# The sample's attention work one phase earlier in an inference step on eight cores

## The chip, the cores and the metric

The kernel runs on all 8 cores of one Trainium2 chip. Every core runs the same program on its own share of the work, and what is measured is the time of the slowest core, in microseconds (us) on the device. The engines of a core are TensorE (PE in the rows, its weight loads PEld), VectorE (DVE), ScalarE (ACT), GpSimd (POOL) and SyncE (SP, which here issues DMA transfers in order from one queue).

## The reference

One inference step of a decoder with two layers, for one prompt of 1024 rows and for 8 samples of one row each, all in float32. Layer 0 projects each row into queries, keys and values of two groups of 8 heads of 64. Group A attends with a forget bias; its sample has 8 pages of 128 cached keys and values. Group B attends over strided windows; its sample reads 3 sets of rows (strides 1, 4, 16) from a stored state. Layer 1 mixes positions in chunks. Each layer ends in a gated feed-forward part. Cut to what the change touches, for one sample:

```python
ka_past = cache_a_k[li, page_table]            # 8 pages of 128 keys
oa = fox_attention(qa, concat(ka_past, ka), concat(va_past, va), c_q, c, pos, pos_k)
idx = (pos_q - first_pos) - dil * j            # dil = 1, 4, 16; j = 0..128
s = einsum(q, take(concat(state_b_k, kb), idx)) * SCALE
ob = sum over dil of softmax-weighted take(concat(state_b_v, vb), idx)
xs = xs + concat(oa, ob) @ w_out
```

So for each group the sample needs products of its query with the past keys, their sum per head, a maximum over all keys, exponentials, a sum, and the values weighted with them.

## The kernel before

Each core takes one block of 128 prompt rows as queries, all 1024 rows as keys (rotated so that its own block stands last), and one sample. The program has these stages, on the clock of the profiled execution: projection A to about 118 us, attention A to about 166, the rest of projection B to 279, attention B to 321, and the layers (output projection, layer 1, feed-forward parts) to the end.

**A projection** is 17 projections of one tile on TensorE: 0 to 7 the keys of 8 blocks (key tiles), 8 the own query, 9 to 16 the values. Each is 24 matmuls of 512 columns: float32 is split into a high and a low half, so each of 8 pieces of a weight takes high weight with high rows (L373), high with low rows (L374), low with high rows (L377). The weights come in 24 units of 512 KB through 4 raw slots; ScalarE writes each unit's high half (`high`, L298), GpSimd the low half (`low`, L305, two instructions of 512 columns), VectorE those of units 0, 1, 3, 21 and 23. A group's units 0 to 11 or 12 to 23 serve keys, own query, values in fours: for B the own query uses 16 to 19, the values 20 to 23. Projections 0 and 1 of B run inside attention A.

**Items.** A projected key or query tile becomes an item: ScalarE squares it (L713), VectorE sums the squares (L529), ScalarE takes a root (L719), VectorE scales (L539, for some also a gain, L544) and rotates it (the last instruction is L561, which counts up `z_done`), TensorE transposes it two projections later (L407), ScalarE keeps it. In group B the order of items on VectorE is key items 0 to 7, the sample's key, the own query, the sample's query. The sample's own projection is made by VectorE: `gemv` accumulates one unit times the sample's row in two instructions (L492, L495), TensorE sums over partitions into bank MISC.

**The sample** of group A: GpSimd gathers 8 key pages (`key_gathers`), multiplies each with the sample's query (`pages_pool`, L1058), VectorE sums each product per head (`page_scores`, L1127). TensorE then runs four small steps between its projections, each in bank MISC: "bias" (L1015, L1016, forget sums), "max" (a transpose of the maxima, L1019), "all" (the maximum to all partitions, L1022), "sum" (L1025); between them VectorE and ScalarE work (L1149 and behind). VectorE multiplies weights into the value pages (`page_values`, L1177) and GpSimd adds them. The sample of group B does the same with the state, in attention B: the loads of `sample_loads` and all that follows wait for the end of projection B, since `kB`, `vB` and `q_b` lie where the projection's rows lie.

**What sets the order.** It is written out by hand: each engine's program calls the functions in turn, and engines wait for each other by semaphores with constant counts. Three tables place the sample's steps on TensorE: `SAMPLE_HALF_WAY` (inside a projection), `SAMPLE_AFTER` (behind one; CH is 8) and `SAMPLE_HEADS` (in attention B, behind a head). SP's queue is strictly in order: a load that waits holds all behind it.

**Attention** goes by pairs of heads: TensorE makes scores (L853), VectorE adds a bias and, with ScalarE's exponentials, normalises (L926, writes `S`), TensorE transposes the weights (L865) and multiplies values (L881).

**The layers** are 164 units of 512 KB in 16 slots: 4 raw ones, then the memory of 6 high and 6 low halves, with 81 or more matmuls in a run on TensorE. The loads of slots 4 to 15 (`load_layer`) wait until the projection has used that half for the last time (`w_used`).

Of the kernel before, what the change touches and what calls it, by code (L numbers as in the profile page):

```python
# [38 lines left out]
SLOTS = RAW + 2 * RING  # L39
UNIT = 1024  # L40
# [54 lines left out]
def build(nc, a):  # L95
    with ExitStack() as ctx:
# [103 lines left out]
        kB = at("kB", x_memory + 36 * K1, [P, 3, DH])  # L200
        vB = at("vB", x_memory + 42 * K1, [P, 3, DH])
        q_b = at("q_b", x_memory + 48 * K1, [P, DH])
# [207 lines left out]
        def project_pe(pe, g):  # L410
# [3 lines left out]
            for t in range(CH):  # L414
                if g == 0 or t >= 2:
                    project(pe, g, t)
                if t >= 2:
                    z_transposes(pe, g, t - 2)
            if g == 0:
# [3 lines left out]
            z_transposes(pe, g, CH - 2)  # L423
            if g == 0:
# [5 lines left out]
            z_transposes(pe, g, Q_OWN)  # L430
            for x in range(CH + 3, 2 * CH + 1):
# [207 lines left out]
        def project_dve(dve, st, g):  # L639
# [8 lines left out]
            for t in range(CH):  # L648
# [11 lines left out]
                elif t < 6:  # L660
                    gemv(dve, 16 + t)
            if g == 0:
# [10 lines left out]
            if g == 1:  # L673
                gemv(dve, 22)
# [67 lines left out]
        def project_act(act, g):  # L742
# [57 lines left out]
            item_store(act, g, Q_SAMPLE)  # L800
            for t in range(2, CH):
# [20 lines left out]
                if t == 4 and g == 1:  # L822
                    sample_act(act, 0)
# [11 lines left out]
        def scores(pe, heads_of_pair):  # L835

            for n in heads_of_pair:
# [3 lines left out]
                if h == 0:  # L841
                    pe.wait_ge(z_kept, (g + 1) * (CH + 1))
                    if g == 0:
# [45 lines left out]
        def attention_pe(pe, g):  # L889

            n0, n1 = g * HEADS, (g + 1) * HEADS
            for n in range(n0, n1):
# [11 lines left out]
                if n in SAMPLE_HEADS:  # L904
                    sample_pe(pe, *SAMPLE_HEADS[n])
# [39 lines left out]
        def attention_dve(dve, st, g):  # L945
# [3 lines left out]
            if g == 1:  # L949
                state_zeros(dve)  # L950
            for n in range(n0, n1):
                weights_normalised(dve, n)
                if n == HEADS + 3:
                    sample_all_max(dve, st, 1)
                if n == HEADS + 4:
                    sample_less_max(dve, 1)
# [3 lines left out]
                if n == HEADS + 1:  # L960
                    state_scores(dve, st)
                if n == HEADS + 5:
                    sample_weights(dve, st, 1)
# [25 lines left out]
        def attention_act(act, g):  # L989
            n0, n1 = g * HEADS, (g + 1) * HEADS  # L990
            for n in range(n0, n1, 2):
                if n > n0:
                    output_kept(act, g, (n - 2 - n0) // 2)
                for k in (n, n + 1):
                    weights_kept(act, k, 0)
                    weights_kept(act, k, 1)
                    if k == HEADS + 4:
                        sample_act(act, 1)
# [6 lines left out]
        SAMPLE_HALF_WAY = {CH + 5: ("max", 0), CH + 6: ("sum", 0)}  # L1005
        SAMPLE_AFTER = {CH + 4: ("bias", 0), CH + 5: ("all", 0)}
        SAMPLE_HEADS = {HEADS + 2: ("max", 1), HEADS + 3: ("all", 1), HEADS + 4: ("sum", 1)}

        def sample_pe(pe, step, g):

            if step == "bias":
                pe.wait_ge(lfs_done, 1)
                pe.wait_ge(vs_kept, 2)
                flat = lambda x: x[:, :, :].rearrange("p g h -> p (g h)")
                nc.tensor.matmul(ps[:, MISC, 0:64], ustrict[:, :], flat(lfp), start=True, stop=False)  # L1015
                nc.tensor.matmul(ps[:, MISC, 0:64], ones[:, :], flat(lfs), start=False, stop=True).then_inc(sm_ps, 1)  # L1016
            if step == "max":
                pe.wait_ge(sm_dve, 4 * g + 1)
                nc.tensor.matmul(ps[0:HEADS, MISC, 64:64 + P], smx[g][:, :], ident[:, :], start=True, stop=True).then_inc(sm_ps, 1)  # L1019
            if step == "all":  # L1020
                pe.wait_ge(sm_dve, 4 * g + 2)
                nc.tensor.matmul(ps[:, MISC, 320:328], ones[0:HEADS, :], sdm[g][:, :], start=True, stop=True).then_inc(sm_ps, 1)  # L1022
# [729 lines left out]
```

## Time and profile before

| | before |
|---|---|
| time, median of 3 runs | 626.45 us (625.53 to 638.29) |
| the profiled execution's own time | 625.71 us |
| its span, slowest core (core 0) | 623.9 us |
| spans of all cores | 611.6 to 623.9 us |
| PE busy | 579.4 us, 93% |
| PEld busy | 516.1 us, 83% |
| DVE busy | 239.1 us, 38% |
| ACT busy | 170.8 us, 27% |
| POOL busy | 121.7 us, 19% |

The time is that of a whole execution; the span is from the first to the last instruction of a core, and the rows below count from its start. Busy shares are averages over stages that are limited in different ways, so what counts for a change is what TensorE waits for in the stage concerned. PEclk is the granted clock of TensorE, as a share of its full speed.

### The profile page before, as it was taken

How to read it: one execution, taken by the hardware profiler on the slowest of the kernel's cores; microseconds unless marked ns; L12 is line 12 of the kernel's file. 1: busy time of each engine (PE TensorE's matmuls, PEld its weight loads, DVE VectorE, ACT ScalarE, POOL GpSimd, SP SyncE). 2: the span in 40 equal slices, each digit the busy share in tenths (PEclk: the TensorE clock that was granted, in tenths of full speed). 3: DMA queues.
4: the chain of work that ended last, by engine and by line, in shares of the span. 5: the costliest groups of instructions: out<-in, count | busy, mean ns of one | idle time of the engine just before them, and what ended most of it. 6: DMA issues, size and time to landing. Idle time of an engine off the chain costs nothing.

```text
span 623.9 us, 9857 instructions; the slowest of 8 cores (611.6 to 623.9 us)
## 1 busy us (share of the span) xinstructions
PE 579.4 (93%) x4130; PEld 516.1 (83%) x4130; DVE 239.1 (38%) x483; ACT 170.8 (27%) x330; POOL 121.7 (19%) x113
## 2 busy tenths in 40 slices
PE   3897997999899998886799999999999999999997
PEld 2685786776688876664589999999999999999997
DVE  3677674615428488495701221110014221111000
ACT  4766615238422423223612000000034020000000
POOL 1003553005642382472321000000010010000000
PEclk9899898999999999998979999999999999999999
DMA  8684221424324033409918899999888888889740
GB/s 238 214 271 133 103 81 33 136 89 158 112 79 142 32 121 98 140 6 209 341 48 258 271 326 308 326 361 327 304 281 271 258 299 287 292 296 304 201 134 19
DMA packets 39659, 123.32 MB, mean 198 GB/s; under 512 B 7840, under 2 KB 9000, under 8 KB 39614
## 3 DMA queue, kind: packets, MB, share of 16 engines
q1 hardware_dynamic: 37042, 116.77, 58.2%
q0 software_dynamic: 1536, 4.23, 2.2%
q10 hardware_dynamic: 1036, 1.68, 0.8%
q8 instruction: 33, 0.54, 0.4%
q14 instruction: 12, 0.10, 0.0%
HBM read 121.04 MB, written 1.63 MB: 197 GB/s over the span
## 4 chain that ended last, share of the span: by engine, by line
PE 72%; DVE 10%; ACT 7%; DMA 6%; issue 3%; POOL 1%; SPq 1%; ACTq 0%; DVEq 0%; POOLq 0%
PE ps L1269 47%; PE ps L377 6%; PE ps L373 6%; PE ps L374 6%; DMA raw<-in_w_in 3%; ACT Xh L703 2%; DVE Xl L477 2%; PE ps L865 2%; PE ps L885 2%; DMA kB<-in_state_b_k 1%; DVE zss L529 1%; DVE acc L495 1%; PE ps L853 1%; ACT Wh L298 1%; DMA bias<-c_dram 1%
## 5 line engine op out<-in xcount | busy, mean ns | idle before, releaser
L1269 PE MATMUL ps<-XS,slot 128*128 128x129 f32 x1792 | 202.0, 275 | 0.0
L1269 PEld LDWEIGHTS ps<-XS,slot 128*128 128x128 f32 x1792 | 201.0, 192 | 0.0
L373 PE MATMUL ps<-Wh,Xh 128*128 128x512 f32 x272 | 113.8, 418 | 16.9 <-ACT Wh L298 9.9
L377 PE MATMUL ps<-Wl,Xh 128*128 128x512 f32 x272 | 109.2, 401 | 1.7 <-POOL Wl L305 1.6
L374 PE MATMUL ps<-Wh,Xl 128*128 128x512 f32 x272 | 108.5, 399 | 0.0
L1269 PE MATMUL ps<-HS,slot 128*128 128x129 f32 x704 | 79.1, 275 | 0.0
L1269 PEld LDWEIGHTS ps<-HS,slot 128*128 128x128 f32 x704 | 78.9, 192 | 0.0
L373 PEld LDWEIGHTS ps<-Wh,Xh 128*128 128x128 f32 x272 | 52.8, 194 | 31.0 <-issue 18.0
L305 POOL TENSOR_TENSOR Wl<-raw,Wh 128x512 fp32r<-128x512 f32 x38 | 50.3, 1351 | 104.2 <-ACT Wh L298 104.2
L377 PEld LDWEIGHTS ps<-Wl,Xh 128*128 128x128 f32 x272 | 52.5, 193 | 15.5 <-POOL Wl L305 2.4
L374 PEld LDWEIGHTS ps<-Wh,Xl 128*128 128x128 f32 x272 | 53.0, 195 | 11.4 <-issue 1.2
L1430 DVE TENSOR_TENSOR sum<-ps,rstd 128x516 f32<-128x516 f32 x26 | 18.1, 695 | 109.4 <-PE ps L1269 109.3
L1355 ACT ACTIVATE gate<-sum 128x258 f32<-128x258 f32 x22 | 9.2, 419 | 137.1 <-DVE sum L1430 137.1
L1413 DVE TENSOR_TENSOR xT<-ps,xT 128x516 f32<-128x516 f32 x8 | 5.6, 696 | 105.5 <-PE ps L1269 105.5
L1496 POOL TENSOR_TENSOR sqT<-sqT 128x258 f32<-128x258 f32 x6 | 3.9, 643 | 181.0 <-ACT sqT L1350 181.0
L495 DVE SCALAR_TENSOR_TENSOR acc<-raw,xs_n,acc 128x512 f32<-128x512 f32 x42 | 33.4, 795 | 1.3
L865 PEld LDWEIGHTS ps<-first_consts,S 128*128 128x128 f32 x128 | 16.5, 160 | 18.6 <-DVE S L926 14.8
L298 ACT ACTIVATE Wh<-raw 128x1024 fp32r<-128x1024 f32 x24 | 24.7, 1052 | 24.2 <-DMA raw<-in_w_in 17.8
L865 PE MATMUL ps<-first_consts,S 128*128 128x128 f32 x128 | 20.4, 311 | 11.7 <-DVE S L926 10.6
L529 DVE TENSOR_REDUCE zss<-zsq 128x8 f32<-128x512 f32 x22 | 15.0, 681 | 37.8 <-ACT zsq L713 37.8
L942 DVE CUSTOM_DVE_ANT_0 S<-ps,bias 128x1024 f32<-128x1024 f32 x16 | 19.2, 1222 | 25.1 <-PE ps L853 21.4
L980 ACT ACTIVATE PT<-ps 128x512 f32<-128x512 f32 x32 | 17.7, 595 | 29.9 <-PE ps L865 29.9
(214 smaller groups left out, 521.5 us busy)
## 6 DMA issues: line engine op xcount, KB each, us to landing
slot<-in_w_layers SPq DMA_DIRECT2D x164, 512.0 KB, 5.5
raw<-in_w_in SPq DMA_DIRECT2D x24, 512.0 KB, 4.3
xt_raw<-in_x_keys_t SPq DMA_DIRECT2D x8, 512.0 KB, 5.7
x_rows<-in_x_keys SPq DMA_DIRECT2D x8, 512.0 KB, 6.0
bias<-c_dram SPq DMA_DIRECT2D x8, 512.0 KB, 4.7
xT<-in_x_own_t SPq DMA_DIRECT2D x1, 516.0 KB, 9.5
out_k_prompt<-zt ACTq DMA_DIRECT2D x2, 256.0 KB, 2.9
out_v_prompt<-V ACTq DMA_DIRECT2D x2, 256.0 KB, 5.6
```

Source lines behind the costliest of these rows:

```text
L298: act.activation(Wh[n % RING][:, :], raw[n % RAW][:, :], ACT.Copy).then_inc(w_high, 1)
L305: ins = eng.tensor_tensor(Wl[n % RING][:, cols], raw[n % RAW][:, cols], Wh[n % RING][:, cols].bitcast(F32), ALU.subtract)
L373: nc.tensor.matmul(out, xh, h, start=k == 0, stop=False)
L374: nc.tensor.matmul(out, xl, h, start=False, stop=False)
L377: last = nc.tensor.matmul(out, xh, l, start=False, stop=k == KT - 1)
L495: ins = dve.scalar_tensor_tensor(acc[b % 2][:, :], rows, xs_n[:, kt:kt + 1], acc[b % 2][:, :], ALU.mult, ALU.add)
L529: dve.tensor_reduce(zss[:, :], zsq[:, :].rearrange("p (h e) -> p h e", h=HEADS), AX, ALU.add).then_inc(z_sum, 1)
L865: ins = nc.tensor.transpose(ps[:, ZBANK + t // 4, t % 4 * P:(t % 4 + 1) * P], S[n % 3][:, t * P:(t + 1) * P], ident[:, :])
L942: dve.tensor_tensor_reduce(S[n % 3][:, :], src, bias[n % 2 if g == 0 else 0][:, :], -SCALE, 3.0e38, ALU.add, ALU.min, smax[:, n % 3, 0:1]) ...
L980: act.activation(PT[n % 2][:, 4 * half:4 * half + 4, :], ps[:, ZBANK + half, :].rearrange("p (t q) -> p t q", t=4), ACT.Copy).then_inc(pt_ ...
L1269: last = nc.tensor.matmul(ps[:, bank + f, 0:TOK], slot[m % SLOTS][:, col:col + P], x[:, kt, :], start=kt == 0, stop=kt == g["last_kt"])
L1430: dve.tensor_tensor(sum4[c % 2][:, :, :], group_out(i), rstd[2 * norm][:, :].unsqueeze(1).to_broadcast([P, 4, TOK]), ALU.mult).then_inc(g_ ...
```

## The change

All edits move the sample's work to an earlier place; no arithmetic is added or left out.

1. *Page products.* GpSimd makes the eight products of the key pages (now `key_products`) ahead of low halves 18, 19, 20 and 22 instead of behind them, and product k waits for key item `PRODUCT_AFTER[k]` to be rotated. VectorE's reduces stand in pairs behind key items 4 to 7, its forget sums behind item 3, the maximum's preparation behind item 7.
2. *The sample's steps of A on TensorE* come earlier: "bias" behind projection 5, "max" behind 8, "all" behind 10, "sum" behind 11.
3. *The state.* `kB`, `q_b`, `vB` lie in four weight slots of the projection (`STATE_SLOTS`, 4, 5, 10, 11) that are free once unit 19 is used; SP loads the state behind unit 23 when projection 8 is done (`w_used` 20), the sample's query behind the third layer unit. Zeros, products, reduces, weights and values of B's sample now run in projection B; its "max" stands behind projection 13, "all" half way in 14, "sum" half way in 15, in bank 3 for A's steps and MISC for B's. The last three additions on GpSimd wait for the end of the projection.
4. *Layer loads.* Slots 4, 5 wait for the state's reduces, 10, 11 for the final addition.

Cut to its core:

```diff
+STATE_SLOTS = (RAW, RAW + 1, RAW + RING, RAW + RING + 1)
...
         def load_layer(sp, m):
...
                 sp.wait_ge(w_used, IN_UNITS - RING + (m - RAW) % RING + 1)
+                if m in STATE_SLOTS[:2]:
+                    sp.wait_ge(s_sum, PAGES + 3)
+                if m in STATE_SLOTS[2:]:
+                    sp.wait_ge(v_add, PAGES + 3)
...
         def project_dve(dve, st, g):
...
+                if g == 1 and t == 3:
+                    sample_forget(dve, st)
+                if g == 1 and t >= 4:
+                    page_scores(dve, (2 * t - 8, 2 * t - 7))
+                if g == 1 and t == CH - 1:
+                    sample_max(dve, st, 0)
...
             item_dve(dve, st, g, Q_OWN)
             if g == 1:
+                sample_all_max(dve, st, 0)
+                state_zeros(dve)
                 gemv(dve, 22)
                 gemv(dve, 23)
             item_dve(dve, st, g, Q_SAMPLE)
             own_score(dve, st, g)
             if g == 1:
-                sample_forget(dve, st)
-                page_scores(dve)
-                sample_max(dve, st, 0)
-                sample_all_max(dve, st, 0)
                 sample_less_max(dve, 0)
                 sample_weights(dve, st, 0)
                 page_values(dve)
+                state_scores(dve, st)
+                sample_all_max(dve, st, 1)
+                sample_less_max(dve, 1)
+                sample_weights(dve, st, 1)
...
-        SAMPLE_HALF_WAY = {CH + 5: ("max", 0), CH + 6: ("sum", 0)}
-        SAMPLE_AFTER = {CH + 4: ("bias", 0), CH + 5: ("all", 0)}
-        SAMPLE_HEADS = {HEADS + 2: ("max", 1), HEADS + 3: ("all", 1), HEADS + 4: ("sum", 1)}
+        PRODUCT_AFTER = (2, 3, 4, 4, 5, 5, 6, 6)
+        SAMPLE_HALF_WAY = {CH + 6: ("all", 1), CH + 7: ("sum", 1)}
+        SAMPLE_AFTER = {5: ("bias", 0), CH: ("max", 0), CH + 2: ("all", 0), CH + 3: ("sum", 0), CH + 5: ("max", 1)}
+        SAMPLE_BANKS = (XBANK + 1, MISC)
...
+        def key_products(pool):
             pool.wait_ge(q_in[0], 16)
             pool.wait_ge(kp_in, 16 * PAGES)
             for k in range(PAGES):
+                wait_done(pool, 1, PRODUCT_AFTER[k])
                 pool.tensor_tensor(pages[k][:, :], pages[k][:, :], q_a[:, :], ALU.mult).then_inc(s_prod, 1)
...
         def state_sums(pool):
...
+            pool.wait_ge(w_used, IN_UNITS)
             for k in (1, 2):
                 pool.wait_ge(v_prod, PAGES + 2 + k)
...
+            state_loads(sp)
-            for m in range(RAW):
+            for m in range(RAW - 1):
                 load_layer(sp, m)
+            for done in z_out:
+                sp.wait_ge(done, 32)
+                sp.dma_start(q_b[:, :], q_dram[1].partition_broadcast(P)).then_inc(q_in[1], 16)
+            load_layer(sp, RAW - 1)
...
@@ block.gpsimd
                     key_gathers(pool)
-            pages_pool(pool)
-            state_pool(pool)
+                    key_products(pool)
+            value_gathers(pool)
+            state_products(pool)
+            page_sums(pool)
+            state_sums(pool)
```

GpSimd's program behind the last gather of a key page (`page_157`), where the low halves of units 18, 19 and 20 (`Wl_99`, `Wl_100`, `Wl_101`) stand before:

```order
L1045 DMA page_157<-in_cache_a_k,row_of 128x512
L305 TENSOR_TENSOR Wl_99<-raw_91,Wh_93 128x512 [waits w_high]
L305 TENSOR_TENSOR Wl_99<-raw_91,Wh_93 128x512
L305 TENSOR_TENSOR Wl_100<-raw_92,Wh_94 128x512 [waits w_high]
L305 TENSOR_TENSOR Wl_100<-raw_92,Wh_94 128x512
...
L1058 TENSOR_TENSOR page_150<-page_150,q_a 128x512 [waits kp_in,q_in0]
```

and the same place after:

```order
L1057 DMA page_157<-in_cache_a_k,row_of 128x512
L1071 TENSOR_TENSOR page_150<-page_150,q_a 128x512 [waits z_done,kp_in,q_in0]
L1071 TENSOR_TENSOR page_151<-page_151,q_a 128x512 [waits z_done]
...
L1071 TENSOR_TENSOR page_157<-page_157,q_a 128x512 [waits z_done]
L306 TENSOR_TENSOR Wl_99<-raw_91,Wh_93 128x512 [waits w_high]
```

The eight products now stand ahead of the low halves, each with a wait for a rotated key item.

VectorE's program before, from the rotation of key item 6 (`zt_132`) over key item 7 (`zt_130`) to its low half 21 (`Wl_102`):

```order
L561 TENSOR_TENSOR zt_132<-rope_u,rope_w 128x8x16 [waits dve_step]
L529 TENSOR_REDUCE zss<-zsq 128x8 [waits z_sq]
...
L561 TENSOR_TENSOR zt_130<-rope_u,rope_w 128x8x16 [waits dve_step]
L305 TENSOR_TENSOR Wl_102<-raw_90,Wh_96 128x512 [waits w_high]
```

and after, where `sA` is the sample's scores and `smx_79` their maxima:

```order
L572 TENSOR_TENSOR zt_132<-rope_u,rope_w 128x8x16 [waits dve_step]
L1148 TENSOR_REDUCE sA<-page_154 128x8 [waits s_prod]
L1148 TENSOR_REDUCE sA<-page_155 128x8 [waits s_prod]
L540 TENSOR_REDUCE zss<-zsq 128x8 [waits z_sq]
...
L572 TENSOR_TENSOR zt_130<-rope_u,rope_w 128x8x16 [waits dve_step]
L1148 TENSOR_REDUCE sA<-page_156 128x8 [waits s_prod]
L1148 TENSOR_REDUCE sA<-page_157 128x8 [waits s_prod]
L1163 SCALAR_TENSOR_TENSOR sA<-sA,ps 128x64 [waits sm_ps,s_sum]
L1165 SCALAR_TENSOR_TENSOR sA<-sown_87,other_consts 128x8
L1166 TENSOR_TENSOR sA<-sA,lf 128x8 [waits dve_step]
L1170 TENSOR_REDUCE smx_79<-sA 128x8 [waits dve_step]
L306 TENSOR_TENSOR Wl_102<-raw_90,Wh_96 128x512 [waits w_high]
```

Page reduces, each waiting for GpSimd, and the preparation of the maximum now stand ahead of VectorE's low halves.

TensorE's program before, from the last matmul of projection 8 to the first matmuls of projection 9 (weight unit 20: `Wh_95`, `Wl_101`):

```order
L377 MATMUL ps<-Wl_100,Xh 128x512
L407 MATMUL ps<-first_consts,zt_132 128x128 [waits z_kept,z_done]
L407 MATMUL ps<-first_consts,zt_132 128x128 x3
L373 MATMUL ps<-Wh_95,Xh 128x512 [waits w_high,z_free]
L374 MATMUL ps<-Wh_95,Xl 128x512
L377 MATMUL ps<-Wl_101,Xh 128x512 [waits w_low_pool]
```

and after:

```order
L382 MATMUL ps<-Wl_100,Xh 128x512
L412 MATMUL ps<-first_consts,zt_132 128x128 [waits z_kept,z_done]
L412 MATMUL ps<-first_consts,zt_132 128x128 x3
L1031 MATMUL ps<-first_consts,smx_79 8x128 [waits sm_dve]
L378 MATMUL ps<-Wh_95,Xh 128x512 [waits w_high,z_free]
L379 MATMUL ps<-Wh_95,Xl 128x512
L382 MATMUL ps<-Wl_101,Xh 128x512 [waits w_low_pool]
```

The "max" step now stands ahead of projection 9 and waits for VectorE's maxima.

## Rows read from the trace of the kernel before

**Rows 1.** The page's head: span, instructions, spans of all cores.

```profile
span 623.9 us, 9857 instructions; the slowest of 8 cores (611.6 to 623.9 us)
```

**Rows 2.** Stretches of core 0: length, busy PE, PEld, DVE, ACT, POOL, then PEclk, DMA, GB/s.

```profile
180.00:279.00 99.00, 93.13 (x426) 73.12 (x420) 72.94 (x141) 29.92 (x52) 50.15 (x40) 1.00 0.30 96
279.00:321.00 42.00, 31.07 (x240) 23.27 (x240) 21.09 (x42) 18.59 (x37) 12.22 (x10) 0.84 0.68 207
321.00:624.00 303.00, 299.24 (x2676) 298.60 (x2676) 48.50 (x84) 31.86 (x56) 7.28 (x12) 1.00 0.82 266
```

**Rows 3.** Timeline of TensorE: start, us, operation, [idle before <- releaser].

```profile
222.13 0.48 PE L373 MATMUL ps<-Wh,Xh 128*128 128x512 f32 x1
...
226.96 0.50 PE L377 MATMUL ps<-Wl,Xh 128*128 128x512 f32 x1 [1.38 <-POOL Wl L305]
...
238.66 0.66 PE L407 MATMUL ps<-first_consts,zt 128*128 128x128 f32 x4 [2.36 <-DVE zt L561]
...
252.47 0.41 PE L1015 MATMUL ps<-lfp,other_consts 128*128 128x64 f32 x2 [1.34 <-ACT v_own_b L819]
...
259.44 0.50 PE L373 MATMUL ps<-Wh,Xh 128*128 128x512 f32 x1
...
281.38 1.97 PE L865 MATMUL ps<-first_consts,S 128*128 128x128 f32 x8 [2.24 <-DVE S L926]
...
295.01 1.95 PE L865 MATMUL ps<-first_consts,S 128*128 128x128 f32 x8 [3.74 <-DVE S L926]
...
318.40 1.31 PE L1033 MATMUL ps<-ones,acc 128*128 128x1 f32 x8
...
320.92 9.28 PE L1269 MATMUL ps<-AH,slot 128*128 128x129 f32 x81 [0.32 <-issue]
```

**Rows 4.** Timeline of TensorE in attention A: scores of two pairs in turn.

```profile
149.45 1.99 PE L853 MATMUL ps<-KTr,QT 64*128 64x512 f32 x8
...
156.10 1.99 PE L853 MATMUL ps<-KTr,QT 64*128 64x512 f32 x8
```

**Rows 5.** Timeline of VectorE: the start of key items 5, 6 and 7.

```profile
204.87 0.69 DVE L529 TENSOR_REDUCE zss<-zsq 128x8 f32<-128x512 f32 x1 [1.81 <-ACT zsq L713]
...
210.78 0.69 DVE L529 TENSOR_REDUCE zss<-zsq 128x8 f32<-128x512 f32 x1 [1.56 <-ACT zsq L713]
...
217.70 0.69 DVE L529 TENSOR_REDUCE zss<-zsq 128x8 f32<-128x512 f32 x1 [4.01 <-ACT zsq L713]
```

**Rows 6.** Timeline of VectorE and GpSimd: accumulations, page products, the sample's key item.

```profile
33.30 1.53 DVE L495 SCALAR_TENSOR_TENSOR acc<-raw,xs_n,acc 128x512 f32<-128x512 f32 x2
...
76.69 3.47 DVE L495 SCALAR_TENSOR_TENSOR acc<-raw,xs_n,acc 128x512 f32<-128x512 f32 x2
...
226.87 10.99 POOL L1058 TENSOR_TENSOR page<-page,q_a 128x512 f32<-128x512 f32 x8
...
227.37 0.67 DVE L529 TENSOR_REDUCE zss<-zsq 128x8 f32<-128x512 f32 x1
...
234.21 1.28 DVE L561 TENSOR_TENSOR zt<-rope_u,rope_w 128x128 f32<-128x128 f32 x1
```

**Rows 7.** Timeline of GpSimd: the low halves of units 18, 19 and 20.

```profile
213.41 8.14 POOL L305 TENSOR_TENSOR Wl<-raw,Wh 128x512 fp32r<-128x512 f32 x6 [22.45 <-ACT Wh L298]
```

**Rows 8.** Timeline of VectorE: the sample's work in projection B.

```profile
246.85 1.37 DVE L1111 TENSOR_TENSOR lfs<-lfs,lfp 128x8 f32<-128x8 f32 x7
...
248.15 4.83 DVE L1127 TENSOR_REDUCE sA<-page 128x8 f32<-128x512 f32 x8
...
253.75 0.29 DVE L1149 TENSOR_REDUCE smx<-sA 128x8 f32<-128x72 f32 x1
...
263.44 0.23 DVE L1168 TENSOR_REDUCE sl<-ps 128x8 f32<-128x72 f32 x1 [2.53 <-PE ps L1025]
...
264.21 10.40 DVE L1177 TENSOR_TENSOR page<-page,sA 128x512 f32<-128x512 f32 x8
...
274.54 1.79 DVE L1177 TENSOR_TENSOR vs_row<-vs_row,sA 1x512 f32<-1x512 f32 x1
```

More of the change, by code:

```diff
@@ L418, in project_pe @@
                     z_transposes(pe, g, t - 2)
+                if g == 1 and t in SAMPLE_AFTER:
+                    sample_pe(pe, *SAMPLE_AFTER[t])
             if g == 0:
@@ L821, in project_act @@
                     act.dma_start(a["v_sample"][g:g + 1], vs_row[g][:, :]).then_inc(vs_out[g], 16)
-                if t == 4 and g == 1:
-                    sample_act(act, 0)
+                if t == 5 and g == 1:
+                    sample_act(act, 1)
             act.wait_ge(v_kept, (g + 1) * CH)
@@ L1061, in pages_pool, with state_products, page_sums @@
                 page_gather(pool, k, a["cache_a_v"], vp_in)
+        def state_products(pool):
+            pool.wait_ge(q_in[1], 16)
+            pool.wait_ge(state_in[0], 16 * 3)
+            pool.wait_ge(b_zero, 2)
+            for k in range(3):
+                pool.tensor_tensor(kB[:, k, :], kB[:, k, :], q_b[:, :], ALU.mult).then_inc(s_prod, 1)
+        def page_sums(pool):
             pool.wait_ge(red_ps, 6)
@@ L1153, in sample_all_max @@
             dve.wait_ge(sm_ps, 2 + 3 * g)
-            st.then(dve.tensor_reduce(sm1[g][:, :], ps[0:HEADS, MISC, 64:64 + P], AX, ALU.max))
+            st.then(dve.tensor_reduce(sm1[g][:, :], ps[0:HEADS, SAMPLE_BANKS[g], 64:64 + P], AX, ALU.max))
             dve.tensor_scalar(sdm[g][:, :], ident[0:HEADS, 0:HEADS], sm1[g][:, 0:1], None, ALU.mult).then_inc(sm_dve, 1)
@@ L1160, in sample_less_max @@
             dve.wait_ge(sm_ps, 3 + 3 * g)
[L1161 removed]
+            dve.tensor_tensor(sS[g][:, :, :], sS[g][:, :, :], ps[:, SAMPLE_BANKS[g], 320:328].unsqueeze(1).to_broadcast([P, KEYS[g], HEADS]),
                               ALU.subtract).then_inc(sm_dve, 1)
@@ L1167, in sample_weights @@
             dve.wait_ge(sm_ps, 4 + 3 * g)
-            st.then(dve.tensor_reduce(sl[g][:, 0, :], ps[:, MISC, 336:336 + 8 * KEYS[g]].rearrange("p (k h) -> p h k", h=HEADS), AX, ALU.add))
+            st.then(dve.tensor_reduce(sl[g][:, 0, :], ps[:, SAMPLE_BANKS[g], 336:336 + 8 * KEYS[g]].rearrange("p (k h) -> p h k", h=HEADS), AX, ALU.add))
             st.then(dve.reciprocal(sl[g][:, 1, :], sl[g][:, 0, :]))
@@ L1571, in _ @@
                 load(sp, n)
-            for m in range(RAW):
+            state_loads(sp)
+            for m in range(RAW - 1):
                 load_layer(sp, m)
+            for done in z_out:
+                sp.wait_ge(done, 32)
+            with nc.allow_non_contiguous_dma("the sample's query, to every partition"):
+                sp.dma_start(q_b[:, :], q_dram[1].partition_broadcast(P)).then_inc(q_in[1], 16)
+            load_layer(sp, RAW - 1)
             sp.wait_ge(zt_ps, 2 * (CH + 1))
             sp.wait_ge(own_done, 2)
-            for done in z_out:
-                sp.wait_ge(done, 32)
             sp.dma_start(bias[0][:, :], a["c_dist"]).then_inc(bias_in[0], 16)
-            sample_loads(sp)
             N_SMALL = groups[1]["units"][-1] + SLOTS
```

69 lines of the change are left out of this document (28 added, 41 removed).

## The prediction

> **What bounds the kernel now.** The page first: core 0 is the slowest of eight [rows 1]; the profiled execution took 625.71 us, 0.74 under the median of the three runs shown, so the sum below is made against 625.71. Then the busy time by stage [rows 2]. The layers, from 321 us on, are TensorE without a gap: 299 of 303 us busy at clock 1.00, and nothing in the change touches them but the moment at which they start. Attention B is the worst stage: TensorE has 31.1 of 42 us and a mean granted clock of 0.84. Projection B has 93.1 of 99 us. Third, the timeline of TensorE with what ended each idle time [rows 3]: in projection B it waits 1.38 us for a low half made by GpSimd, 2.36 for the rotated own query, and 1.34 for a copy that frees bank MISC; in attention B the rows show 2.24 and 3.74 us for normalised weights, which VectorE makes in program order behind the sample's work. Projection B ends at 281.38 - 2.24 = 279.14, the layers start at 320.92. The change can therefore win in two places only, attention B (41.8 us) and the 5.1 us of waits in projection B, and what it puts into projection B must find room there.
>
> **Gain: attention B without the sample.** The same code ran clean in attention A: one pair of heads took 156.10 - 149.45 = 6.65 us [rows 4]. B needs three such pairs, 19.95; a last pair without new scores (1.99 long), 4.7; a wait of about 0.6 for that pair's first weights (an estimate between nothing and the 2.24 of [rows 3]); and the sample's columns up to the layers, 320.92 - 318.40 = 2.5 [rows 3]. That is 27.8 instead of 41.8: **-14.0 us**. Nothing of the state holds it up: its last three GpSimd additions start with the end of projection B and are asked for 25 us later.
>
> **Cost 1: VectorE falls behind in the key tiles.** Ahead of key item 6, which starts at 210.78 now, VectorE gets the log-forget sums (1.37, one block of seven) and four page reduces (4.83 / 8 = 0.60 each, 2.4) [rows 8]. Each page product also starts just when VectorE has begun the sample's two accumulations. Two of those take 1.53 us alone and 3.47 with GpSimd at work [rows 6], so one GpSimd operation met costs (3.47 - 1.53) / 2 = 0.97; products 0, 1, 2 and 4 are met, 3.9. Sum 7.7; VectorE's idle time there is 1.81 + 1.56 = 3.4 [rows 5]. Item 6 starts 4.3 late, at 215.1, and is rotated 2.9 later (213.69 - 210.78, as item 7's idle time began at 217.70 - 4.01), at 218.0.
>
> The Trainium skill (SBUF — State Buffer, § Who interferes with whom) has a rule that speaks against putting GpSimd's products here: a VectorE instruction with two SBUF inputs and a GpSimd instruction that reads SBUF exclude each other for the whole of the instruction that comes first. By that rule one meeting costs the product's whole 1.37 us, not 0.97, and the sum would be 1.6 higher. The trace agrees on who waits: beside the products the one-input reduce still takes 0.67 [rows 6].
>
> **Cost 2: GpSimd and ScalarE behind it.** Products 6 and 7 wait for item 6, and low halves 18, 19, 20 are queued behind them on GpSimd. Two products at 10.99 / 8 = 1.37 [rows 6] end at 220.7; the low halves at 8.14 / 3 = 2.7 each [rows 7] end at 223.4, 226.1 and 228.8 instead of 216.1 to 221.6. TensorE wants low 18 in projection 8, at about 220.1: in projection 9 the 14 matmuls ahead of the third low half took 226.96 - 1.38 - 222.13 = 3.45 [rows 3], so all 24 take 5.9, and 222.13 - 5.9 + 3.45, plus 0.45 for the bias step put ahead (an estimate from its first half's 0.41, [rows 3]), is 220.1. It waits 3.3, then 1.3 for low 19, six matmuls on. On ScalarE the square root of item 6 waits for VectorE's reduce, and the four high halves and item 7's square are queued behind it, so item 7 starts 4.3 late as well, at 222.0. It is the same work as the sample's key item: that one took 227.37 to 235.49, 8.1 us, beside the products [rows 6], and needs about 3.6 alone (2.9 plus 0.7 for its gain). GpSimd is busy to 228.8, so I take 7.3: rotated at 229.3.
>
> **Cost 3: TensorE at the first maximum.** Page reduces 6 and 7 (1.2) and the maximum's preparation, 254.04 - 252.98 = 1.06 [rows 8], end at 231.6. TensorE stands at the new "max" step behind projection 8; the two waits for low halves disappear in this one. Projection 9 starts at 232.0, not 222.13 [rows 3]: **+9.9 us**. With no meeting at all the same sum gives 224.4, +2.2.
>
> **Cost 4: the second maximum.** From 222.13 to 259.44 there are 37.3 us; without the three waits (5.1), the bias step (0.45) and the max step (0.35, an estimate by the bias step), which now stand ahead, 31.4; less projections 12 and 13 (11.8 at 5.9 each) TensorE is at the first "sum" 19.6 later, 251.6. VectorE from 231.6: two low halves, which are four two-input instructions, 3.3 (at [rows 6] 3.1 alone and 6.9 if all are met; GpSimd has only gathers to issue then, so near the lower end); the items and sums from 227.37 to 246.85, 19.5 less the 4.5 that the products cost the first of them, 15.0; the maximum, the state's zeros and the subtraction put among them, about 1.8 (small ones at the 0.29 of [rows 8], two zeros at some 0.5). That is 251.7; 2.5 later [rows 8] it has the sum back, so TensorE, done with the sum, goes on at about 253.8 after a wait of 2.2. Weights 264.21 - 263.44 = 0.8 make 255.0. The page values took 10.40 + 1.79 = 12.1 with seven GpSimd additions beside them; three state products come on top, between 0 and 2.9 by the price of a meeting, as the query's landing decides; I take 1: 268.1. State reduces 1.8 and preparation 1.1: 271.0. TensorE has done 12 and 13 by 265.6 and waits **5.4 us** at the second "max". From there 0.35 and the 19.7 us that follow 259.44, plus 0.3 for one more small step: projection B ends at 291.3, **+12.2**.
>
> **Clock.** Attention B lost 42 x 0.16 = 6.7 us to the lower of the two clock levels (1.2 of 2.4 GHz) behind its waits, three of them over or about 2 us: 2.2 each. The wait of 2.36 in projection B left that stage at 1.00 [rows 2, 3]. Of the new waits only the last is not swallowed by another behind it: between 0 and 2.2, I take **+1.1**.
>
> **At nothing.** The bias step now waits for attention A's last scores, long past. The weight slots that hold the state are loaded after its use, in order, so all later loads queue behind the final addition at about 296 (291.3 and three at 1.37); the layers start 23 us later. Without that cover each unit late would hold the layers by its own 1.8 us (303 / 164).
>
> **Sum:** -14.0 + 12.2 + 1.1 = -0.7, so 625.0 us.
>
> **Rivals.**
> *The products run beside VectorE for nothing* (chance 0.20). For it: they start after the accumulation has begun, and reduces are not slowed [rows 6]. Then projection 9 starts at 224.4, the first sum is done at 245.5, values end at 258.9, the second maximum is ready at 261.8 and projection B ends at 282.1, +3.0: 614.7 us. Against it: the 3.47 and the 8.1 of [rows 6].
> *Both maxima are ready when TensorE comes* (0.07): the change does all it can, -14.0 - 5.1 = 606.6 us. Against it: twelve microseconds of page values lie ahead of the second, beside eleven of projections.
> *The clock falls in projection B* (0.13): its five waits (3.3, 1.3, 4.5, 2.2, 5.4) are as many as attention B had; if they cost the same 6.7 instead of 1.1, 630.6 us, slower than before. For it: [rows 2, 3]; against: all but the last are followed by a wait for VectorE, which takes up slow matmuls. It decides from a loss of 2 us on; beyond 639 it needs the low level for over 25 us.
>
> **How the numbers follow.** The forecast, 621 to 631, has 0.60. Its lower neighbours reach 614.7; upward the open prices add: values 1.9, clock 1.1, low halves 1.9 (two of four met), item 7 0.8, the last pair's wait 1.6, together 632.3. Range 615 to 632, which leaves out about 0.2. What can be told from no change is 2% of 626.45, 12.5 us. Faster by more needs the second rival or more than the first gives: 0.09. Slower by more: 0.05. Within 2%: 0.86.
>
> **What would show it.** Right: attention B of about 28 us at clock near 1.00, and two new waits of TensorE in projection B, at the first "max" (projection 9 starting near 232) and at the second (about 5 us), with VectorE's accumulations at 1.7 beside products. Wrong: projection 9 starting before 226, the second "max" without a wait, projection B ending before 283 or after 296, or attention B above 31 us.

## The result, and the profile after

The changed kernel takes 624.25 us (median of 20 runs, 617.48 to 644.26), the kernel before 626.36 (20 runs, 622.79 to 682.22). The ratio is 0.994 (95% interval 0.9916 to 0.9964), about 3.8 us faster; the two medians differ by 2.1 us, and a later comparison gave 0.9963 (0.9922 to 1.0004), an interval that just reaches no change. So the gain is some 2 to 4 us. 625.0 was forecast. The profiled execution below took 626.78 us, more than the median. In some executions here, of any kernel, some of the cores ran for over 70 us at the lower clock: the ratios leave those executions out, and the stage times leave out those cores where it began before the layers, so some experiments below have stage times only.

From the timeline of TensorE on each core, with the first matmul of projection 5 as zero, so that a core's late start doesn't count:

| us | core 0 before | core 0 after | median of 8 cores before | after |
|---|---|---|---|---|
| start to projection 5 | 198.5 | 197.5 | 195.6 | 196.7 |
| projection 5 to projection 9 | 23.7 | 32.2 | 23.7 | 32.0 |
| projection 5 to the end of projection B | 80.7 | 91.0 | 80.9 | 90.6 |
| attention B | 41.8 | 27.1 | 36.1 | 27.1 |
| layers | 303.0 | 304.6 | 303.0 | 304.6 |

The page's head and the busy time by stage of core 0 (columns as in [rows 2]; projection B, attention B, layers):

```profile
span 625.0 us, 9863 instructions; the slowest of 8 cores (611.4 to 625.0 us)
```

```profile
179.70:288.50 108.80, 97.90 (x426) 76.79 (x427) 81.10 (x159) 30.51 (x53) 58.94 (x47) 0.95 0.39 118
288.50:315.50 27.00, 23.77 (x232) 17.62 (x231) 12.63 (x24) 17.09 (x34) 3.80 (x3) 1.00 0.58 198
315.50:620.00 304.50, 300.96 (x2676) 300.35 (x2676) 48.50 (x84) 31.85 (x56) 7.28 (x12) 0.99 0.82 265
```

Attention B is clean, 27.0 to 27.1 us on every core, at clock 1.00. Projection B is 10 us longer, and its clock, 1.00 in [rows 2], is now 0.95. The slowest core changed: core 0 has 620.1 us, core 5 has 625.0. So the gain is smaller than core 0 shows: attention B had been 41.8 on core 0 alone and 34.5 to 38.4 on the others, while every core pays 5 to 12 us in projection B. The timeline of TensorE on core 0, its waits and the start of the layers (to be read against [rows 3]):

```profile
221.52 0.50 PE L382 MATMUL ps<-Wl,Xh 128*128 128x512 f32 x1 [2.40 <-POOL Wl L306]
...
224.44 0.50 PE L382 MATMUL ps<-Wl,Xh 128*128 128x512 f32 x1 [1.25 <-POOL Wl L306]
...
229.40 0.39 PE L1031 MATMUL ps<-first_consts,smx 128*8 128x128 f32 x2 [3.31 <-DVE smx L1170]
...
266.24 0.58 PE L1031 MATMUL ps<-first_consts,smx 128*8 128x128 f32 x2 [3.92 <-DVE smx L1170]
...
315.52 9.69 PE L1290 MATMUL ps<-AH,slot 128*128 128x129 f32 x70 [0.32 <-issue]
```

There are two waits for low halves and one at each "max": 10.9 us instead of 5.1. And the timeline of VectorE and GpSimd beside them (to be read against [rows 5 to 8]):

```profile
195.62 1.30 POOL L1071 TENSOR_TENSOR page<-page,q_a 128x512 f32<-128x512 f32 x1 [5.66 <-DMA page<-in_cache_a_k,row_of]
...
209.95 2.45 DVE L506 SCALAR_TENSOR_TENSOR acc<-raw,xs_n,acc 128x512 f32<-128x512 f32 x2
...
213.51 0.67 DVE L540 TENSOR_REDUCE zss<-zsq 128x8 f32<-128x512 f32 x1
...
215.85 0.22 DVE L571 TENSOR_TENSOR rope_w<-zt,rope_k 128x64 f32<-128x64 f32 x1
...
218.98 7.91 POOL L306 TENSOR_TENSOR Wl<-raw,Wh 128x512 fp32r<-128x512 f32 x6
...
219.39 0.69 DVE L540 TENSOR_REDUCE zss<-zsq 128x8 f32<-128x512 f32 x1 [1.80 <-ACT zsq L732]
...
225.68 1.30 DVE L571 TENSOR_TENSOR rope_w<-zt,other_consts 128x64 f32<-128x64 f32 x1
227.02 0.29 DVE L572 TENSOR_TENSOR zt<-rope_u,rope_w 128x128 f32<-128x128 f32 x1
...
252.21 9.31 DVE L1198 TENSOR_TENSOR page<-page,sA 128x512 f32<-128x512 f32 x8
...
254.55 4.69 POOL L1085 TENSOR_TENSOR kB<-kB,q_b 128x512 f32<-128x512 f32 x3 [12.46 <-DMA q_b<-q_dram]
```

Key item 6 starts at 213.5, item 7 at 219.4, and item 7 is rotated at 227.3 because the low halves run beside it: the same rotation step of 64 columns takes 0.22 us alone and 1.30 beside GpSimd.

### The profile page after: what moved, and what is told of

It is laid out like the page before. It is cut to its first block, busy times and chain, and to the rows that moved or that the text cites. A ratio compares the mean times of both kernels' runs of the same rounds, so it can differ in the third digit from the quotient of the medians.

```text
span 625.0 us, 9863 instructions; the slowest of 8 cores (611.4 to 625.0 us)
## 1 busy us (share of the span) xinstructions
PE 581.8 (93%) x4130; PEld 517.0 (83%) x4130; DVE 237.8 (38%) x483; ACT 170.0 (27%) x330; POOL 122.3 (20%) x113
## 4 chain that ended last, share of the span: by engine, by line
PE 70%; DVE 14%; ACT 7%; DMA 5%; issue 3%; SPq 0%; POOL 0%; ACTq 0%; DVEq 0%
PE ps L1290 47%; PE ps L378 5%; PE ps L382 5%; PE ps L379 5%; DMA raw<-in_w_in 3%; DVE acc L506 3%; ACT Xh L722 2%; DVE Xl L488 2%; PE ps L876 2%; DMA bias<-c_dram 2%; DVE zss L540 2%; ACT Wh L299 1%; DVE page L1198 1%; PE ps L888 1%; PE ps L908 1%
## 5 line engine op out<-in xcount | busy, mean ns | idle before, releaser
L378 PE MATMUL ps<-Wh,Xh 128*128 128x512 f32 x272 | 115.1, 423 | 16.6 <-ACT Wh L299 9.8
L382 PE MATMUL ps<-Wl,Xh 128*128 128x512 f32 x272 | 111.8, 411 | 6.2 <-POOL Wl L306 5.7
L379 PE MATMUL ps<-Wh,Xl 128*128 128x512 f32 x272 | 110.6, 406 | 0.0
L378 PEld LDWEIGHTS ps<-Wh,Xh 128*128 128x128 f32 x272 | 54.0, 198 | 31.3 <-issue 18.1
L306 POOL TENSOR_TENSOR Wl<-raw,Wh 128x512 fp32r<-128x512 f32 x38 | 50.0, 1343 | 80.9 <-ACT Wh L299 80.9
L506 DVE SCALAR_TENSOR_TENSOR acc<-raw,xs_n,acc 128x512 f32<-128x512 f32 x42 | 37.1, 883 | 1.3
L759 ACT ACTIVATE V<-ps,stat 128x512 f32<-128x512 f32 x16 | 10.9, 683 | 52.4 <-PE ps L382 52.3
L488 DVE SCALAR_TENSOR_TENSOR Xl<-xt_raw,first_consts,Xh 128x128 fp32r<-128x128 f32 x64 | 17.6, 346 | 14.7 <-ACT Xh L722 14.7
```

The lines of the kernel that those rows point to most:

```text
L306: ins = eng.tensor_tensor(Wl[n % RING][:, cols], raw[n % RAW][:, cols], Wh[n % RING][:, cols].bitcast(F32), ALU.subtract)
L378: nc.tensor.matmul(out, xh, h, start=k == 0, stop=False)
L379: nc.tensor.matmul(out, xl, h, start=False, stop=False)
L382: last = nc.tensor.matmul(out, xh, l, start=False, stop=k == KT - 1)
L488: ins = dve.scalar_tensor_tensor(Xl[:, m, cols], xt_raw[t % 2][:, m, :], gains[:, 0, m:m + 1], Xh[:, m, cols].bitcast(F32), ALU.mult, ALU. ...
L506: ins = dve.scalar_tensor_tensor(acc[b % 2][:, :], rows, xs_n[:, kt:kt + 1], acc[b % 2][:, :], ALU.mult, ALU.add)
```

## Experiments

Stage times are medians over the cores, counted from the start of projection 5: "9" is the start of projection 9 (32.0 in the changed kernel), "end" the end of projection B (90.6; 88.7 in a later execution of the same kernel, whose expectation stands here). So a difference of 2 us in "end" between two executions shows nothing by itself.

> The changed kernel unchanged, timed on the same chip as the others of this call. All theories: ratio to the kernel before 0.992 to 0.997; projection 9 starts 31 to 35 us after projection 5, projection B ends after 86 to 93, attention B takes 27.1 on every core; the eight page values take 8.2 to 9.3 us.

It gave 31.7, 88.7 and 27.05, ratio 0.9963 as above; the values took 11.5 us on one core and 7.1 on another, outside the 8.2 to 9.3 that were expected.

### The state's loads alone

This is the kernel before with only the place and the loads, zeros and products of the state changed, and what they need (the bank of group A's steps, the waits of the layer loads):

```diff
-        kB = at("kB", x_memory + 36 * K1, [P, 3, DH])
+        kB = at("kB", ring + 4 * UNIT * STATE_SLOTS[0], [P, 3, DH])
...
+            state_loads(sp)
```

> One part of the change alone: the state lies in the free weight slots and is loaded, zeroed and multiplied in projection B; the page products, the sample's steps and the state's reduces, maximum, weights and steps are where the kernel before has them. Theory: projection B costs what it did before (80 to 82 us from projection 5 to its end), and attention B takes 34 to 36 us, as on the cores of the kernel before whose state landed early (34.5), since only the wait for the state's products is gone (3.74 us and what follows it on the slowest core): time 618 to 622. Rival: attention B is long because of where the state's work stands in VectorE's program, whatever its loads do: 37 to 42 us, time 624 to 627.

9 at 23.7, end 80.6, attention B 31.3 to 34.0 (32.2), ratio 0.9911 (0.9886 to 0.9937). Attention B on core 0:

```profile
278.50:310.00 31.50, 25.18 (x240) 18.73 (x241) 19.58 (x39) 18.18 (x37) 8.51 (x7) 1.00 0.33 114
```

The theory holds, and attention B is shorter than its 34 to 36. Loading the state early, which costs projection B nothing, is worth as much as the whole change. The rest of the change takes another 5.1 us out of attention B and puts 8 to 10 into projection B.

### Short products

```diff
-                pool.tensor_tensor(pages[k][:, :], pages[k][:, :], q_a[:, :], ALU.mult)
+                pool.tensor_tensor(pages[k][:, 0:32], pages[k][:, 0:32], q_a[:, 0:32], ALU.mult)
```

> GpSimd multiplies 32 of the 512 columns of each key page and leaves the rest of the product out; every wait and every VectorE instruction stays. Theory (products hold VectorE and push GpSimd's low halves): VectorE's accumulations beside products take 1.5 instead of 2.44 us, the waits for low halves 18 and 19 go, projection 9 starts 27 to 28 us after projection 5 instead of 32.0. Rival (the reduces and sums put into VectorE's program are what costs, the products run beside it for nothing): projection 9 starts at 31 to 32.

9 at 27.3, end 83.8. On core 0, VectorE, GpSimd and TensorE (which reached projection 5 4.8 us earlier here):

```profile
202.38 1.61 DVE L506 SCALAR_TENSOR_TENSOR acc<-raw,xs_n,acc 128x512 f32<-128x512 f32 x2
...
208.88 7.99 POOL L306 TENSOR_TENSOR Wl<-raw,Wh 128x512 fp32r<-128x512 f32 x6
...
219.71 0.39 PE L1031 MATMUL ps<-first_consts,smx 128*8 128x128 f32 x2 [2.64 <-DVE smx L1170]
```

The theory's number is met: of the 8.4 us by which projection 9 is late, 4.7 are the products' running time, on VectorE and ahead of the low halves. For the 3.7 left there remain the reduces, the low halves beside item 7 and the place of the step; no run separates them.

### The first maximum later, and the products earlier

```diff
-            if g == 1:
-                sample_pe(pe, *SAMPLE_AFTER[CH])
...
+            if g == 1:
+                sample_pe(pe, *SAMPLE_AFTER[CH + 1])
...
```

> One edit to the changed kernel: TensorE's first "max" step stands behind projection 9 instead of 8. Measured from the start of projection 5, the median core of the changed kernel starts projection 9 after 32.0 us and ends projection B after 90.5. Theory (VectorE's chain is the limit): the wait of 3.3 us at the step goes, but VectorE makes low half 21 behind the maximum, so TensorE waits 2 to 3 us for that in projection 9 instead, and what is left of the gain is taken by a longer wait at the second "max": projection B ends within 1.5 us of 90.5, time within 1.5 us of the changed kernel. Rival (the step only stands too early): the 3.3 us are kept to the end, projection B ends at about 87, time 3 us lower.

9 at 28.2, but end 93.9, later than with the change. The timeline of TensorE and VectorE on core 0:

```profile
231.11 0.49 PE L382 MATMUL ps<-Wl,Xh 128*128 128x512 f32 x1 [3.63 <-DVE Wl L306]
...
268.47 0.58 PE L1031 MATMUL ps<-first_consts,smx 128*8 128x128 f32 x2 [6.10 <-DVE smx L1170]
```

```profile
252.26 11.51 DVE L1198 TENSOR_TENSOR page<-page,sA 128x512 f32<-128x512 f32 x8
```

The wait moved to low half 21, as the theory said; the loss neither theory had foreseen. The page values took 11.5 us instead of 9.3, which is 2.2 us of it, and the next section says why. Next, as an edit of its own, seven of the eight products one item earlier:

```diff
-        PRODUCT_AFTER = (2, 3, 4, 4, 5, 5, 6, 6)
+        PRODUCT_AFTER = (2, 2, 3, 3, 4, 4, 5, 5)
```

> One edit to the changed kernel: the products wait for key items 2, 2, 3, 3, 4, 4, 5, 5 instead of 2, 3, 4, 4, 5, 5, 6, 6, so that low halves 18 to 20 no longer stand behind item 6. Theory: the waits for low halves 18 and 19 (2.6 to 4.5 us together) go; VectorE's key items lose the same to the products as now, item 7 is rotated 1 to 2 us sooner, and TensorE waits longer at the first "max" (4 to 6 us): projection 9 starts 30 to 31 us after projection 5 instead of 32.0, projection B ends 1 to 2 us sooner. Rival: the products meet more of VectorE's work at items 2 to 5, item 6 is late by as much, and projection 9 starts at 32 or later.

9 at 31.5, end 91.4: half of the waits for low halves went, the wait at the first maximum grew from about 3.0 to 4.1, and the end came no sooner. Neither theory has it: the start of 9 is between the two.

### The state's products behind the page values

```diff
             pool.wait_ge(b_zero, 2)
+            pool.wait_ge(v_prod, PAGES)
             for k in range(3):
```

> One wait added to the changed kernel: GpSimd starts the three state products only when VectorE has finished the eight page values. Over the runs so far the eight values took between 4.9 and 12.6 us in steps of 1.1, more the sooner the first state product started behind the first value (4.9 us where it came 4.2 behind, 8.2 at 2.5, 11.5 at 0.8, 12.6 at 0.4). Theory (each GpSimd operation met costs one step): the eight values take 4.9 us, the products follow at about 1.0 to 1.7 each, the state's maxima are ready 1 to 3 us sooner, the wait of TensorE at the second "max" falls from 2.8 to 3.9 us to 1 to 2, projection B ends 1 to 4 us before 90.5 us after projection 5. Rival (what the values lose or win the products win or lose, since the state's reduces wait for them anyway): the values are shorter, and the second "max" is no sooner, 90.5 as before.

End 85.0, ratio 0.9856 (0.9796 to 0.9917). VectorE and TensorE on core 0:

```profile
248.39 4.91 DVE L1199 TENSOR_TENSOR page<-page,sA 128x512 f32<-128x512 f32 x8
```

```profile
259.30 0.38 PE L1031 MATMUL ps<-first_consts,smx 128*8 128x128 f32 x2 [0.84 <-DVE smx L1171]
```

The theory holds, and the end is sooner than its 1 to 4 us (5.6 before 90.6, 3.7 before 88.7). The wait at the second maximum fell to 0.8 us on every core. Without the added wait, the start of the first product behind the first value, over 48 cores (eight each of six kernels), sorts the time of the eight values without a single overlap:

| first product behind first value, us | 8 page values, us |
|---|---|
| 4.2 | 4.9 |
| 3.0 to 3.4 | 7.1 |
| 2.4 to 2.9 | 8.2 |
| 1.8 to 2.3 | 9.3 |
| 1.3 to 1.8 | 10.4 |
| 0.6 to 1.2 | 11.5 |
| 0.4 or less | 12.5 |

The 40 cores of five more runs fit, with 4.9 us from 3.7 on. The steps are 1.1 us, so the reading is that each GpSimd operation met costs VectorE 1.1 us, and that a value which is held up meets the next operation too, the additions behind the products among them; the added wait, which leaves nothing to meet, gives 4.9 us on all eight cores. If the sample's query lands sooner, the products start sooner and this gets worse: on core 0 with the first maximum later, the values started at the same time as in the changed kernel and the products 1.5 us sooner (253.09 instead of 254.55).

### The second maximum later

```diff
-        SAMPLE_HALF_WAY = {CH + 6: ("all", 1), CH + 7: ("sum", 1)}
+        SAMPLE_HALF_WAY = {CH + 7: ("all", 1)}
...
-        SAMPLE_AFTER = {..., CH + 5: ("max", 1)}
+        SAMPLE_AFTER = {..., CH + 6: ("max", 1), CH + 7: ("sum", 1)}
```

> One edit to the changed kernel: the state's steps on TensorE stand one projection later, "max" behind 14, "all" half way in 15, "sum" behind 15. Theory: the wait at the second "max" (2.8 to 3.9 us) goes, with the lower clock that follows it (2 to 3 us), since VectorE has the maxima 3 to 4 us after the end of projection 13 and a projection takes 5.9: projection B ends 4 to 6 us earlier, after 85 to 86.5 from the start of projection 5; attention B stays at 27 to 28, time 4 to 6 us below the changed kernel. Rival: VectorE has the state's weights too late for the first scores of attention B, which then grows by 3 to 4 us to 30 to 31, and nothing is gained.

End 84.2, attention B 27.05; no wait at the second maximum on the six cores that count. The same kernel once more, for its time:

> The kernel with the state's steps one projection later on TensorE, once more, for its time, which the first look did not give. From that look: projection B ends 84 to 85 us after projection 5 instead of 90.5, attention B takes 27.0. Theory: ratio to the kernel before 0.985 to 0.989, since the wait at the second maximum and the lower clock behind it are gone. Rival: 0.992 to 0.996, if the slowest core gives it back in the layers.

End 84.1, attention B 27.05, ratio 0.9878 (0.9813 to 0.9944): as the theory has it, though the interval also reaches the rival's. This one edit gives 4.6 to 6.5 us at the end of projection B.

### The waits filled

```diff
+        def filler(pe, count, n, t):
+            pe.wait_ge(w_high, n + 1)
+            for _ in range(count):
+                nc.tensor.matmul(ps[:, XBANK, :], Xh[:, 0, t * P:(t + 1) * P], Wh[n % RING][:, 0:DH], start=True, stop=True)
```

It is called ahead of the wait for low half 18 (8 matmuls) and of both maxima (10 and 12).

> Added to the changed kernel: matmuls like a projection's into an unused bank, 8 ahead of the wait for low half 18, 10 ahead of the first "max", 12 ahead of the second (0.23 us each, so 1.8, 2.3 and 2.8 us, each no longer than most cores wait there). Theory (the clock falls because TensorE stands still there): the stretches at the lower of the two clock levels in projection B, one to three of 3.4 us or twice that on each core, become fewer than half, projection B ends 2 to 4 us sooner than 90.5 us after projection 5, time 2 to 4 us below the changed kernel. Rival (the level falls there whatever TensorE does): as many stretches, projection B ends 0 to 1 us later.

End 86.7, ratio 0.988 (0.9853 to 0.9907). TensorE on core 0, the fillers ahead of both maxima with the step behind each, and the clock over the same 88 us (columns as in [rows 2]), changed kernel first, cores 0 and 5, then filled, core 0 (core 5 and all others have 1.00 too):

```profile
226.24 2.54 PE L400 MATMUL ps<-Wh,Xh 128*128 128x512 f32 x10
229.53 0.39 PE L1040 MATMUL ps<-first_consts,smx 128*8 128x128 f32 x2 [0.75 <-DVE smx L1179]
...
261.89 2.88 PE L400 MATMUL ps<-Wh,Xh 128*128 128x512 f32 x12
264.88 0.39 PE L1040 MATMUL ps<-first_consts,smx 128*8 128x128 f32 x2
```

```profile
198.00:286.00 88.00, 77.12 (x329) 59.58 (x328) 64.50 (x122) 23.66 (x40) 48.92 (x38) 0.94 0.33 101
...
198.00:286.00 88.00, 78.10 (x324) 60.66 (x324) 65.55 (x126) 22.63 (x40) 49.69 (x38) 0.90 0.32 99
```

```profile
198.00:286.00 88.00, 84.46 (x381) 65.51 (x381) 65.08 (x125) 24.98 (x43) 50.33 (x39) 1.00 0.36 112
```

The first maximum is ready no sooner (9 at 31.9), but the clock stays at its upper level on all eight cores, where the changed kernel has 0.90 to 0.98. Matmuls whose result nobody reads make the kernel 2 to 4 us faster at the end of projection B. From the second "max" to that end it takes 19.8 us on every core, where the changed kernel takes 19.8 to 22.5 (22.1 on core 0).

### Four edits together, and two steps too far

The products and both maxima as above, and on VectorE:

```diff
+                if g == 1 and t == CH - 1:
+                    low(dve, 21)
                 if g == 1 and t >= 4:
                     page_scores(dve, (2 * t - 8, 2 * t - 7))
...
-                low(dve, 21)
                 low(dve, 23)
```

> Four edits to the changed kernel together: products behind items 2, 2, 3, 3, 4, 4, 5, 5; VectorE's low half 21 ahead of the last two page reduces and the maximum; the first "max" behind projection 9; the state's "max" behind 14, "all" half way in 15, "sum" behind 15. Theory: projection 9 starts about 25 us after projection 5 (32.0 now, 23.6 before the change), with waits of 1 to 3 us for low halves 20 and 21 in it, no wait at either maximum; projection B ends 80 to 83 us after projection 5 (90.5 now, 80.9 before the change), attention B 27 to 28: time 612 to 617 us, ratio to the kernel before 0.977 to 0.985. Rival (VectorE's chain is as long as before and only the places of the waits change): projection B ends at 87 to 90, time 620 to 624.

616.0 us, ratio 0.9834 (0.9806 to 0.9861): no kernel here has a lower one. 9 at 26.8, later than the theory's 25, end 82.6, attention B 27.06, no wait at either maximum. Core 0, the same three stages, and the first and the longest of TensorE's waits:

```profile
183.30:283.40 100.10, 95.09 (x426) 73.79 (x427) 78.00 (x159) 30.41 (x54) 59.09 (x47) 1.00 0.41 127
283.40:310.50 27.10, 23.85 (x234) 17.72 (x232) 12.64 (x24) 17.11 (x34) 3.80 (x3) 1.00 0.61 203
310.50:613.00 302.50, 299.31 (x2676) 298.66 (x2676) 48.51 (x84) 31.86 (x56) 7.30 (x12) 1.00 0.83 267
```

```profile
223.73 0.50 PE L382 MATMUL ps<-Wl,Xh 128*128 128x512 f32 x1 [0.96 <-POOL Wl L306]
...
234.04 0.50 PE L382 MATMUL ps<-Wl,Xh 128*128 128x512 f32 x1 [1.29 <-POOL Wl L306]
```

Six waits of over 0.3 us are left on core 0, 4.6 us in all, none over 1.3, and the clock stays up by itself. Alone, the second maximum later gave most of this (end 84.1); the products earlier only moved a wait, the first maximum later lost, and low half 21 sooner was not run alone. That the products held back behind the page values would add to the four is not shown; they were not run together. Then the high halves sooner (ScalarE makes 18 and 19 ahead of the root of item 6):

```diff
             act.activation(zsq[:, :], src, ACT.Square).then_inc(z_sq, 1)
+            if g == 1 and x == CH - 2:
+                high(act, 18)
+                high(act, 19)
...
```

> Two edits more to the version with four edits (products sooner, low half 21 sooner, both maxima later): ScalarE makes high halves 18 and 19 between the square and the root of key item 6 instead of behind its root, and high halves 22 and 23 ahead of the store of key item 7. Theory: in that version ScalarE stood 5 us idle for VectorE's sum of item 6 with the two high halves behind it, so GpSimd's low halves 18 to 20 began 2 to 3 us late; TensorE's waits of 0.8 to 1.7 us for them (four of them, 3.9 us in all on core 0) fall to 1 us or less in all, projection 9 starts 24 to 25 us after projection 5 (26.7 now), projection B ends after 80 to 81 (82.6 now), time 613 to 615 us. Rival: low halves that start sooner meet VectorE's items 6 and 7 instead, VectorE's chain gets longer, and TensorE waits for low half 21 or for item 7 as long as it did for GpSimd: 82 to 83, 616 us.

9 at 24.9, end 83.8, ratio 0.9834 (0.9786 to 0.9883). The theory fails and the rival's mechanism shows, with an end even later than its 82 to 83: the low halves meet VectorE's items, and TensorE has one long wait in place of the short ones. With low half 21 ahead of item 7:

```diff
+                if g == 1 and t == CH - 1:
+                    low(dve, 21)
                 item_dve(dve, st, g, t)
...
-                if g == 1 and t == CH - 1:
-                    low(dve, 21)
```

> One edit more to the version with the high halves sooner, in which TensorE's only wait of projection B over 0.6 us was 5.2 us for low half 21 (VectorE made it behind the rotation of key item 7): VectorE makes low half 21 ahead of key item 7. Theory: the wait for low half 21 goes; item 7 is rotated 1.3 to 3.5 us later, and TensorE, which transposes it behind projection 9, waits 0 to 2.5 us there: projection B ends 79 to 82 us after projection 5 (84.1 with the high halves sooner, 82.6 in the version with four edits, 80.9 before the change), attention B 27.1, time 612 to 616 us. Rival: item 7 loses all that low half 21 wins, the wait at its transposes is 4 to 5 us, projection B ends at 83.5 to 85.

9 at 24.7, end 84.5, ratio 0.9872 (0.9816 to 0.9928). Again it is the rival's end, though not by its mechanism: the waits are for a high half and another low half. TensorE on core 0 with the high halves sooner, then on core 3 with low half 21 first:

```profile
230.97 0.80 PE L382 MATMUL ps<-Wl,Xh 128*128 128x512 f32 x1 [5.20 <-DVE Wl L306]
```

```profile
226.76 0.50 PE L378 MATMUL ps<-Wh,Xh 128*128 128x512 f32 x1 [1.12 <-ACT Wh L299]
...
229.38 0.79 PE L382 MATMUL ps<-Wl,Xh 128*128 128x512 f32 x1 [1.89 <-POOL Wl L306]
```

## Why the prediction came out, point by point

The total, 625.0, stands 0.75 above the measured 624.25, but that it is so near is luck: the cost in projection B was put too high, the clock too low, and the sum was made for core 0. Between the profiled executions core 0 gained 3.8 us instead of 0.7 (1.0 of it ahead of projection 5), while core 5, 612.8 before, has 625.0 now.

- **Attention B**: 27.8 forecast, 27.1 measured, -14.7 instead of -14.0 on core 0. Right for core 0; the median core gained 9.
- **Cost 1, items behind products.** A product met was taken as 0.97; the accumulation shows 2.45 instead of 1.53, so 0.9. Item 6 was put at 215.1 and starts at 213.5, 214.5 on the clock of before (this core reached projection 5 1.0 us earlier). Right within a microsecond.
- **Cost 2, low halves and item 7.** Waits of 3.3 and 1.3 forecast, 2.40 and 1.25 measured. Item 7 was to start at 222.0 and starts at 219.4, 220.4 on the clock of before; its 7.3 us to the rotation were 7.9. Right in kind.
- **Cost 3, first maximum**: projection 9 at 232.0 (+9.9) forecast, 229.7 measured, +8.6 from projection 5. The short products show the mechanism: with them it is +3.7, so the products do not run beside VectorE for nothing, and the first rival fails.
- **Cost 4, second maximum**: a wait of 5.4 forecast, 3.92 measured on core 0 (2.8 to 3.9 elsewhere), the wait of 2.2 at the first "sum" did not come. The page values with three products were 13.1 forecast and about 11; they depend on when the query lands, in steps of 1.1. This is the term that was mis-sized: the second maximum was put at 271.0 and came at 267.2 on the clock of before, so VectorE's path was summed 3 to 4 us too long.
- **Clock**: +1.1 forecast, since "of the new waits only the last is not swallowed by another behind it". This step missed: the term was too low. One core's rows could not show it: in the kernel before, the wait of 2.36 us for the rotated own query left core 0 at clock 1.00 (238 to 243 us), but the same wait brought cores 4, 5 and 7 to the lower level (0.66 on core 4, 237 to 242 us). Behind the last wait alone core 0 loses 2.3 us (22.1 instead of 19.8 from the second "max" to the end). Ahead of it filling gave another 1.6 us on core 0: the second maximum came at 67.1 from projection 5 instead of 68.8, its page values began 0.5 sooner and took 8.2 us instead of 9.3. Whether the clock did that, or the values' steps of 1.1, no run separates. The third rival, given 0.13, was right in part: the clock does fall behind these waits, but filling them gives back 2 to 4 us and not 6.7. The layers, 303.0 us before, also begin slower now, on six cores of eight (304.6) instead of one, which was not forecast at all; the kernel with filled waits has the same on six cores, so filling does not take it away, and what causes it is open. Both together are some 3.6 to 5.5 us, and the path that was summed too long made up for it.
- **At nothing**: the layer loads held nobody up; the layers start after 0.32 us of idle time, which no load ended.

The range (615 to 632) held, and "within 2%" was the likeliest case. What was not seen beforehand: that the early loads alone give this much, and that the place of the state's steps, one projection too early, costs 4.6 to 6.5 us (end 84.1 instead of 88.7 or 90.6).

The Trainium skill (SBUF — State Buffer, § Who interferes with whom) says that a VectorE instruction with two SBUF inputs and a GpSimd instruction that reads SBUF lock each other out for a whole instruction. The rows agree on who waits: a VectorE step of 0.22 us takes 1.30 beside GpSimd's, and one-input reduces keep their 0.67. The price of a meeting, 0.9 to 1.1 us here, is less than the whole of a GpSimd operation, 7.91 / 6 = 1.3.

## What to carry to other kernels

When work is moved to fill another engine's idle time, look at where TensorE will stand when that engine has finished, and try its step one stage later than the earliest possible place. A step that waits costs its wait and often the clock behind it; but see what then comes first in the other engine's program: here the later place won at the second maximum and lost at the first, until low half 21 and the products had moved too. Price a stage on all cores, not on the slowest alone, since another core may then be the slowest. Ask first which part of a change costs nothing: here the early loads, which alone gave as much as all of it.

## What was not expected of the hardware

VectorE and GpSimd fall into step with each other: beside the three products and the additions, eight page values take 4.9, 7.1, 8.2, 9.3, 10.4, 11.5 or 12.5 us, never between, and some 0.5 us of difference in start decides the step. And a wait of TensorE can cost more than its own time: the same projection B, its first maximum ready no sooner, has a granted clock of 1.00 on all cores with 30 filling matmuls and 0.90 to 0.98 without.
